# Windowed attention with a sink: the sink's exponential joins the running sum on GpSimd, and the denominator product moves one step later

## The edit

GpSimd gets a tenth addition per head: once the head's sums are done and the sink's exponential is written, it adds that row to row 96 of `acc`. The pair of products with the sink's row is left out, and one pair over `acc` gives the whole denominator. `spread` on TensorE and `inverse_sum` on ScalarE of head n-1 move from step 1 to step 2 of head n; `finish` on VectorE stays at step 2.

```diff
-            NA = 9
+            NA = 10
...
+                        if u == NU - 1:
+                            pool.wait_ge(s["es"], n + 1)
+                            pool.wait_ge(s["ad"], NA * n + NA - 1)
+                            pool.tensor_tensor(ac[96:97, :], ac[96:97, :], ql[n % QS][96:97, :].bitcast(F32), ALU.add)\
+                                .then_inc(s["ad"], 1)
+                            pool.wait_ge(s["ad"], NA * (n + 1))
...
                         for c in range(2):
-                            pe.matmul(ps(NB, BANK, slice(64 * c, 64 * c + 64)), ones[:, 0:64],
-                                      acc[n % 2][:, c * BANK:(c + 1) * BANK], start=True, stop=False)
-                        pe.wait_ge(s["es"], n + 1)
-                        for c in range(2):
-                            mm = pe.matmul(ps(NB, BANK, slice(64 * c, 64 * c + 64)), ones[96:97, 0:64],
-                                           ql[n % QS][96:97, c * BANK:(c + 1) * BANK].bitcast(F32), start=False, stop=True)
+                            mm = pe.matmul(ps(NB, BANK, slice(64 * c, 64 * c + 64)), ones[:, 0:64],
+                                           acc[n % 2][:, c * BANK:(c + 1) * BANK], start=True, stop=True)
                         mm.then_inc(s["bc"], 1)
...
-                            if u == 1 and n:
+                            if u == 2 and n:
                                 spread(n - 1)
...
-                            if u == 1 and n:
+                            if u == 2 and n:
                                 inverse_sum(n - 1)
```

## The program it belongs to

```python
s_ctx = jnp.einsum('bqkgd,bckd->bkgqc', qi, k_ctx).astype(jnp.float32) * scale
s_win = jnp.einsum('bqkgd,bskd->bkgqs', qi, ki).astype(jnp.float32) * scale
s_win = jnp.where(valid, s_win, NEG_INF)
p = jax.nn.softmax(jnp.concatenate([s_ctx, s_win, sink_col], axis=-1), axis=-1)[...]
o = einsum(p[ctx], v_ctx) + einsum(p[window], vi)
```

## Where the time went without the edit

| | before |
|---|---|
| time, median of 3 | 3049.51 us |
| profiled execution: time, span | 3050.67 us, 3048.9 us |
| busy share of the span: TensorE, VectorE, ScalarE, GpSimd | 96%, 59%, 44%, 23% |
| this attention's steady stretch, 2075 to 2270 us: TensorE, VectorE, ScalarE, GpSimd busy | 191.44, 122.35, 127.64, 107.16 us |
| mean granted TensorE clock there | 1.00 |
| product with the sink's row (L3250), 12 heads | 48 records, 12.9 us |
| Ln and Exp of the inverse (L3402, L3404) | 0.60 us each |
| GpSimd: add over 1024 columns (L3153), cast of 512 columns (L3146) | 2.36, 0.61 us |
| VectorE: maximum over 512 columns, the last of a head's eight (L3496) | 0.69 us |

### Profiler output for the unedited kernel

How to read it: one execution, slowest core, us unless ns; L and a number is a source line. 1 busy time by engine, 2 the same in 40 slices (tenths; PEclk the granted TensorE clock), 3 DMA queues, 4 the chain that set the end, 5 groups by cost and what they waited for, 6 DMA issues and landing times. The chain is left out here.

```text
span 3048.9 us, 38038 instructions
## 1 busy us (share of the span) xinstructions
PE 2911.8 (96%) x13994; PEld 2106.6 (69%) x13994; DVE 1811.4 (59%) x2476; ACT 1349.0 (44%) x2138; POOL 702.6 (23%) x509
## 2 busy tenths in 40 slices
PE   5998999999999999999999999969999999999999
PEld 2563444444478888889998887834548788888887
DVE  5124655556536888888863444346653878887442
ACT  4014565655624444446652432136662544445231
POOL 0002555555610233330000000034550133331000
PEclk9998999999999999999999999979999999999999
DMA  9920000000030222225664431032211122224453
GB/s 380 375 93 2 5 3 4 4 2 2 7 117 29 83 83 83 83 83 175 189 206 126 143 102 49 35 73 65 59 46 48 64 83 83 83 83 148 137 171 100
DMA packets 101750, 282.86 MB, mean 93 GB/s; under 512 B 12129, under 2 KB 27745, under 8 KB 94562
## 3 DMA queue, kind: packets, MB, share of 16 engines
q1 hardware_dynamic: 101602, 280.88, 28.4%
HBM read 237.97 MB, written 27.26 MB: 87 GB/s over the span
## 5 line engine op out<-in xcount | busy, mean ns | idle before, releaser
L1370 ACT ACTIVATE z_wh<-part 128x512 fp32r<-128x512 f32 x266 | 166.3, 629 | 337.1 <-PE PS L1241 194.3
L1746 DVE TENSOR_TENSOR z_wdl<-part,z_wdh 128x512 fp32r<-128x512 f32 (+3 forms) x208 | 148.8, 721 | 256.5 <-ACT z_wdh L1423 256.3
L1241 PE MATMUL PS<-s_uh,z_wl 128*128 128x512 f32 x736 | 286.6, 389 | 0.0
L1240 PE MATMUL PS<-s_ul,z_wh 128*128 128x512 f32 x736 | 286.5, 389 | 0.0
L1239 PE MATMUL PS<-s_uh,z_wh 128*128 128x512 f32 x736 | 286.4, 389 | 0.0
L1423 ACT ACTIVATE z_wdh<-part 128x512 fp32r<-128x512 f32 (+3 forms) x208 | 135.3, 655 | 303.1 <-DMA part<-in_w_down 302.0
L2403 POOL TENSOR_TENSOR X<-X 128x1024 f32<-128x1024 f32 x96 | 229.3, 2388 | 63.1 <-ACT X L2629 62.2
L1667 DVE TENSOR_TENSOR z_wl<-part,z_wh 128x512 fp32r<-128x512 f32 x266 | 218.4, 833 | 34.4 <-ACT z_wh L1370 34.4
L1226 POOL TENSOR_TENSOR part<-part,part 128x512 f32<-128x512 f32 x38 | 56.5, 1487 | 775.1 <-DMA part<-in_w_up 775.1
L2629 ACT ACTIVATE X<-PS 128x512 f32<-128x512 f32 x252 | 145.0, 593 | 143.0 <-PE PS L2425 135.6
L2725 DVE TENSOR_REDUCE part<-PS 128x1 f32<-128x512 f32 (+1 forms) x312 | 161.8, 579 | 17.1 <-PE PS L2528 16.3
(11 more groups left out here) (410 smaller groups left out, 7565.9 us busy)
## 6 DMA issues: line engine op xcount, KB each, us to landing
part<-in_w_up SPq DMA_DIRECT2D x132, 512.0 KB, 3.6
part<-in_mod_w SPq DMA_DIRECT2D x48, 1024.0 KB, 7.4
part<-in_w_down SPq DMA_DIRECT2D x96, 256.0 KB, 2.7
gated<-part SPq DMA_DIRECT2D x44, 512.0 KB, 2.6
part<-gated SPq DMA_DIRECT2D x87, 256.0 KB, 5.2
part<-in_w_down SPq DMA_DIRECT2D x32, 384.0 KB, 3.1
part<-in_w_down SPq DMA_DIRECT2D x32, 320.0 KB, 3.2
part<-in_w_down SPq DMA_DIRECT2D x48, 192.0 KB, 2.4
```

Source lines behind the costliest of these rows:

```text
L1240: pe.matmul(bank_, w_h, x_l, start=False, stop=False, skip_group_check=further)
L1241: return pe.matmul(bank_, w_l, x_h, start=False, stop=stop, skip_group_check=further)
L1370: act.activation(wh[i][:, :], full[b][i], ACT.Copy).then_inc(s["hi"], 1)
L1746: dve.tensor_tensor(wdl[j][:, :width(e)], wd[j][:, :width(e)], wdh[j][:, :width(e)].bitcast(F32), ALU.subtract).then_inc(s["wdl"], 1)
```

## A guess before measuring

TensorE was taken to bound the kernel, with at most 12 us to win. Delays of 6.5 us in ten heads, 1.5 for norms, 1.0 back and 1.3 at the end made about 8 us slower: 3057.5 us, range 3047 to 3067.

## Timing with the edit

Change in run time: +0.47%.

The changed kernel takes 3068.35 us (median of 8 runs) against 3052.40 us for the kernel before (median of 8 runs, measured beside it). One of the changed kernel's runs, at 3647.27 us with a granted clock of 0.746, was in a slower state and is left out of the ratio. The ratio is 1.0047, with a 95% interval from 1.0034 to 1.0061: slower, by some 14 us. The median itself lies 1.4 us above the range of the prediction (3047 to 3067); the ratio applied to 3049.51 gives 3063.8.

What follows compares the result with a forecast made beforehand.

Steps and rivals of the forecast that it cites:

- TensorE bounds, with at most 12 us to win: TensorE, busy 191 of 195 us in the steady stretch, loses the sink's products, 1.0 us in each of 12 heads.
- The addition costs as much on one partition as on 128: GpSimd's sink addition, one partition by 1024 columns, was estimated at 2.36 us from the nearest row, an addition over 1024 columns.
- The chain: From GpSimd's sink addition through exponentials, inverse, finish and negation to TensorE's transposing product, which starts about 1.0 us later.
- Heads summed: Over the heads: six delayed by 0.7 to 1.0 and four by 0.4, 6.5 us; norms add 1.5, the eleventh returns 1.0.
- norms at step 2: In one head, TensorE's norms at step 2 were to add 1.5 us.
- the eleventh: The eleventh head was to give back 1.0 us.
- the 0.4 that the prediction gave to four heads: Where no cast comes between GpSimd's additions, in four heads, the delay was put at about 0.4 us each.
- The end: After the last head TensorE already waits for GpSimd; an addition of 2.36 replacing a product of 1.0 costs 1.3 us.
- The total: Whole kernel: about 8 us slower, 3057.5 us; chances 0.08 faster, 0.50 within 0.3%, 0.42 slower.

## Afterwards

### Why the prediction was right, and what it mis-sized

**The main cause.** The kernel became slower by 0.47% because the denominator product, and the inverse behind it, moved to step 2. VectorE's multiplication by the inverse (finish) stands in its queue ahead of a head's last maximum and its negation, and TensorE's in-order queue soon needs the negation, or finish itself. In the 11 heads that can be measured TensorE's waits for VectorE's finish and negation grew from 1.6 to 12.0 us, and these heads took 8.1 us longer although 11.8 us of products were gone. With the step moved alone, and all else as before, the heads took 17.4 us longer and the kernel 1.0048 times as long. With the product put back at step 1, and all else of the change kept, they took 212.93 us against 213.05 (2.2 us less in the first ten, 2.1 more in the last, which ran at a lower clock), and the kernel was as fast as before (1.0000). So the move costs 0.47 to 0.48% whether GpSimd's addition or the second pair of products is there. The addition only uses up what leaving out the pair would save: without it, and with the product still at step 2, the kernel took 1.0008 times as long as before.

**TensorE bounds, with at most 12 us to win: right.** The prediction counted 1.0 us in each of 12 heads. At step 2 the pair of products left out is worth 11.8 us over 11 heads, the move that came with it cost 17.4 us there and the addition on GpSimd 2.6, which leaves the measured 8.1. About 1.5 us of both the 11.8 and the 17.4 is the lower clock in one head of the kernel with the step moved alone.

**The addition costs as much on one partition as on 128: right.** It was estimated at 2.36 us and took 2.36 (1x1024, median of 12). The Trainium skill, in "GPSIMD Engine Reference", section "3.1 Elementwise — side-by-side cycle accounting", gives 4497 ns for an addition of 2048 fp32 elements per partition; half of that is an estimate of 2.25 us, near the measured one.

**The chain: right in order and size in four heads, not the chain of the other six.** The prediction followed the addition, a cast, the next addition, the exponentials of step 3, Ln and Exp, finish, the last maximum and the negation, and let TensorE's transposing product, which waits for the negation, start about 1.0 us later. In head 4, from whose rows this was worked out, it starts 1.1 us later counted from the sink's exponential, 11.69 in place of 10.59 us. But the chain runs over the addition only in heads 3, 4, 6 and 7, which added 3.5 us together. In heads 1, 2, 5, 8, 9 and 10, which added 4.2, ScalarE's Ln waited 0.2 to 0.5 us for the denominator product: there finish is late because TensorE comes to that product late, at step 2. Leaving out the addition made the first four heads 2.5 us shorter and the other six together 0.2. The prediction gave every head's delay to the addition. TensorE comes to the product later still by a wait that the prediction left out: the denominator products at step 1 had covered VectorE's reading of a maximum, for which TensorE now waits 0.24 us in each of seven heads and 0.80 in each of three.

**Heads summed: close, by terms that err against each other.** For ten heads 6.5 us were expected, 1.5 more for norms at step 2 of the first of them, and 1.0 back from the eleventh: 7.0, against 8.1 measured. Heads 2 to 10 added 7.5 us in place of the 6.5 for all ten: none of them stayed at the 0.4 that the prediction gave to four heads, the smallest added 0.6. Head 1, which has norms at step 2, added only 0.2, where TensorE already waited before, 1.6 us in one wait for finish. The eleventh gave nothing back but added 0.4. Its finish now ends at 2284.97, and ScalarE's rounding of the output (L602), which waits for finish, stands in ScalarE's queue ahead of the last exponentials, so TensorE waits 1.23 us for these. The kernel before has neither wait:

```profile
2283.58 1.39 DVE L3022 TENSOR_TENSOR part<-X,PS 64x512 f32<-64x512 f32 x2 [9.21 <-ACT PS L3406]
2284.99 1.06 ACT L602 ACTIVATE out_h<-part 128x1024 fp32r<-128x1024 f32 x1 [0.66 <-DVE part L3022]
2285.96 0.85 ACT L3394 ACTIVATE part<-PS 128x384 f32<-128x384 f32 x2
2286.86 0.87 PE L3231 MATMUL PS<-part,part 128*64 128x256 f32 x8 [1.23 <-ACT part L3394]
```

That is the same late finish once more, by way of ScalarE's queue.

**The end: mis-sized.** After the last head TensorE waits for GpSimd, and a loss of 2.36 for the addition less 1.0 for the product, so 1.3 us, was expected. It cost 2.5 us up to the output stage and 1.2 more within it. The missing term is the clock. TensorE, idle for 4.67 us in place of 2.04, came back at the lower one: its pair of denominator products took 1.98 us for 1.08, and then seven pairs of output products took 0.88 to 1.19 us, against four before, where 0.62 is usual. These are about 0.9 and 1.2 us, which with the 1.3 make up most of the 3.7. In the kernel without the addition the wait was 1.4 us, the denominator products took 1.08, and the output products 0.70 and then 0.62 us. From the last sink exponential to the output stage it took 2.43 us, with the addition 6.63.

**The total.** About 8 us slower was forecast, 0.26%. A time within 0.3% had the highest chance, 0.50, and slower by more had 0.42; the second is what came, at 0.47% or 14 us. The direction was right, and so was what stands at the chain's end, a later finish and negation in front of TensorE; the path to it was right in four heads of ten. The term that was short is the end, with 1.3 us for 3.7, and the heads by 1 us. That the sum for the heads came out so near is in part luck. About 2.5 us between the 11.8 that the traces place and the ratio's 14.3 are within the interval.

### What to carry to other kernels

Moving a wait out of one engine's queue moves all that hangs on its result: before a step is put later, list in each consumer's queue what stands behind it, and who waits for that. What stood ahead of the old place also changes: the moved products had covered a wait of 0.24 to 0.80 us for VectorE. Taking 1.0 us a head off the bounding engine, with the product at its old place, left the whole kernel as fast as before, since TensorE then waited 0.2 to 1.1 us in each head for the replacement on another engine (2.36 us), 7.6 us of the 11.8 saved, and since that replacement lengthened the end. Putting one multiplication of VectorE, which is only 59% busy, behind its negation moved single heads by -1.8 to +3.1 us (the clock's share included), so such an engine's order matters where the bounding engine waits for its results.

### What the runs showed of the hardware that was not expected

A wait of only about two microseconds on TensorE could cost more than its length, by the granted clock. The windows of the changed kernel with VectorE's finish put behind the negation, core 0, whose head 5 has the wait of 2.16 us (columns: stretch, length, busy time of each engine, granted clock, share of DMA, GB/s):

```profile
2158.00:2162.00 4.00, 2.63 (x19) 1.20 (x15) 3.07 (x5) 2.61 (x5) 3.08 (x4) 1.00 0.26 63
2162.00:2166.00 4.00, 3.21 (x6) 1.12 (x8) 0.88 (x2) 0.23 (x1) 1.22 (x2) 0.70 0.00 0
2166.00:2170.00 4.00, 4.00 (x27) 1.63 (x23) 2.46 (x4) 3.27 (x6) 0.00 (x0) 0.87 0.00 0
2170.00:2174.00 4.00, 3.96 (x20) 1.95 (x18) 3.02 (x5) 1.77 (x4) 2.91 (x3) 1.00 0.43 94
```

The clock fell towards the lower of its two levels (1.2 GHz) after the wait and was granted in full again from 2170. This is why head 5 lost 3.1 us against the change, where the wait itself grew by 1.5; heads 2 and 8 lost 2.9 each. The length of the wait doesn't settle it: in the same execution head 1 waited 2.46 us at the same place and the clock stayed at 1.00, as it did in two other kernels, while with the step moved alone it fell to 0.70 and then 0.87 behind that very wait. In the changed kernel with the product put back at step 1 the last head ran partly at 0.50, after waits of 0.56 and 1.27 us within 3 us, and took 14.65 us against 12.55 before:

```profile
2270.00:2274.00 4.00, 2.87 (x10) 1.45 (x10) 0.00 (x0) 3.93 (x7) 2.35 (x1) 0.65 0.00 0
2274.00:2278.00 4.00, 3.90 (x9) 1.14 (x10) 0.63 (x1) 1.46 (x3) 3.75 (x3) 0.50 0.01 4
2278.00:2282.00 4.00, 4.00 (x26) 2.10 (x25) 0.74 (x2) 2.45 (x5) 2.11 (x4) 1.00 0.00 0
```

In the second of these stretches a pair of denominator products took 1.97 us in place of 1.08. The kernel before, the changed one and that with finish later have the same two waits at the full clock; with the step moved alone (0.80, then 0.77) and without the addition (0.78, then 0.79) it fell too. What made the difference is open. It also means that a difference of 1 to 2 us in one head between two traces can be the clock alone. The Trainium skill, in "TensorE: Matmul & The Clock Gate", section "What's actually happening", names two states, at half and at full clock. The traces agree, with 1.98 against 1.08 us, and 0.50 against 1.00 granted.
